# Eight weight blocks held in the gather ring's place, and experts chosen in two lots of heads

## What was changed

Eight of the 12 blocks of `hyb_w_in` are loaded once, at the start, into the columns of `work` that the gather ring uses later, and both tiles' projections read them there. The other four stream as before. Each of the first eight gathers waits until tile 1's projection has read the kept block in its place. For tile 0 of layer 0 alone, the choosing after the lists is a function `select` on four heads: it runs once after the first eight lists and once after the last eight, and the gathers of the first 64 experts wait for the first lot only.

```diff
+        kept = []
+        kept_landed = [sem(f"kept_landed{i}") for i in range(RING)]
+        def keep(r, view, chunks, cols):
+            if r == len(kept):
+                kept.append((view, chunks, cols))
+            return "kept", r
+        def kept_flat(r):
+            _, chunks, cols = kept[r]
+            return work[:, r * SLOT:r * SLOT + chunks * cols]
...
         def slot_wait(pe, n):
+            if isinstance(n, tuple):
+                pe.wait_ge(kept_landed[n[1]], 16)
+                return
             pe.wait_ge(w_landed[n % SLOTS], 16 * (n // SLOTS + 1))
...
-                slots = [(weights(block(k, n0), per, wn), k) for k in range(0, chunks, per)]
+                slots = []
+                for k in range(0, chunks, per):
+                    r = n0 // wide * (chunks // per) + k // per
+                    slots.append((keep(r, block(k, n0), per, wn) if r < keeps else weights(block(k, n0), per, wn), k))
...
-        def route(layer, t, beside=None):
+        def route(layer, t, beside=None, halved=False):
+            lots = [range(0, EH // 2), range(EH // 2, EH)] if halved else [range(EH)]
...
-            routed[layer, t] = experts_ready.plan()
+            routed[layer, t] = [experts_ready.plan() for _ in lots]
...
+                def select(lot, ready):
+                    h0, n_heads = lot[0], len(lot)
+                    lists, picks = slice(2 * h0, 2 * (h0 + n_heads)), slice(h0 * TOP, (h0 + n_heads) * TOP)
...
+                    e.scalar_tensor_tensor(expert[:, t, picks], p0, float(NK), p1, ALU.mult, ALU.add
+                                           ).then_inc(experts_ready.sem, 1)
+                    if ready < routed[layer, t][-1]:
+                        e.wait_ge(experts_ready.sem, ready)
...
                 for b in range(4):
                     made[b + 1]("dve", e)
                     key_units[b].wait_emptied(e)
                     top16(halves[4 * b:4 * b + 4])
+                    for lot, ready in zip(lots, routed[layer, t]):
+                        if lot[-1] == 2 * b + 1:
+                            select(lot, ready)
...
-        feed_forward(0, [0], enter_hybrid)
+        feed_forward(0, [0], enter_hybrid, halved=True)
...
+            for r, (view, _, _) in enumerate(kept):
+                sp.dma_start(kept_flat(r), view).then_inc(kept_landed[r], 16)
             for n, (view, chunks, cols) in enumerate(stream):
...
-                if n % P == 0:
-                    pool.wait_ge(experts_ready.sem, ready)
+                if n % (P // len(ready)) == 0:
+                    pool.wait_ge(experts_ready.sem, ready[n % P * len(ready) // P])
...
                 if n >= RING:
                     pool.wait_ge(*freed(n - RING))
+                else:
+                    pool.wait_ge(*given_back["kept", n])
```

More of the change, by code:

```diff
@@ L298, in blocks_of @@
             return block
+        kept = []
[7 more added lines that the diff above has]
+            return work[:, r * SLOT:r * SLOT + chunks * cols]
         def slot_ap(n):
+            if isinstance(n, tuple):
+                return kept_flat(n[1]).rearrange("p (c n) -> p c n", c=kept[n[1]][1])
             _, chunks, cols = stream[n]
@@ L407, in project, with project_parts @@
             stage(pe=pe, points=points, **{engine: other})
-        def project_parts(xT, w, chunks, cols, empty, engine, tiles, first=None):
+        def project_parts(xT, w, chunks, cols, empty, engine, tiles, first=None, keeps=0):
             per, wide = blocking(chunks)
@@ L1006, in enter_hybrid @@
             units = [turns.take() for _ in range(2)]
-            project_pe, project_act, _, _ = project_parts(hT, a["hyb_w_in"], DC, EVEN_COLS, empty_even, "act", [1])
+            project_pe, project_act, _, _ = project_parts(hT, a["hyb_w_in"], DC, EVEN_COLS, empty_even, "act", [1],
+                                                            keeps=RING)
             def dve(e):
@@ L1050, in hybrid @@
                 project_pe, project_act, _, emptied = project_parts(hT, a["hyb_w_in"], DC, EVEN_COLS, empty_even, "act",
-                                                                    tiles, first)
+                                                                    tiles, first, RING)
                 def rotate_behind(e):
@@ L1225, in top16, with take_point @@
                     end_round()
+                def take_point():
+                    if not halved:
+                        rest.pop(0)("dve", e)
+                def select(lot, ready):
+                    h0, n_heads = lot[0], len(lot)
+                    lists, picks = slice(2 * h0, 2 * (h0 + n_heads)), slice(h0 * TOP, (h0 + n_heads) * TOP)
+                    n = n_heads * TOP
+                    link(e.tensor_copy(best_f[:, lists, :], best_at[:, lists, :].bitcast(U32)))
+                    take_point()
+                    cf = key_scores.rearrange("p n k -> p (n k)")[:, 0:n_heads * 64].rearrange("p (h m) -> p h m", h=n_heads)
+                    b4 = best[:, lists, :].rearrange("p (h s) k -> p h s k", s=2)
+                    for at, i0, ni, nj in ((0, 0, 1, 16), (16, 1, 3, 8), (40, 4, 4, 4), (56, 8, 8, 1)):
+                        link.add(e.tensor_tensor(
+                            cf[:, :, at:at + ni * nj].rearrange("p h (i j) -> p h i j", i=ni),
+                            b4[:, :, 0, i0:i0 + ni].unsqueeze(3).to_broadcast([P, n_heads, ni, nj]),
+                            b4[:, :, 1, 0:nj].unsqueeze(2).to_broadcast([P, n_heads, ni, nj]), ALU.add))
+                    link.wait()
+                    top16([(cf[:, j, :], top[:, h0 + j, :], top_at[:, h0 + j, :].bitcast(U32)) for j in range(n_heads)],
+                          [] if halved else [rest.pop(0) for _ in range(5)])
+                    at = top_at.rearrange("p n k -> p (n k)")[:, picks].bitcast(I32)
+                    p0, p1 = pick[0][:, picks], pick[1][:, picks]
+                    at_f, eight, four = place[:, picks], eighth[:, picks], quarter[:, picks]
+                    row, col = hi[:, picks], lo[:, picks]
+                    link.add(e.tensor_scalar(p0.bitcast(I32), at, 3, None, ALU.arith_shift_right))
+                    link.add(e.tensor_scalar(p1.bitcast(I32), at, 2, None, ALU.arith_shift_right))
+                    link(e.tensor_copy(at_f, at))
+                    link.add(e.tensor_copy(eight, p0.bitcast(I32)))
+                    link(e.tensor_copy(four, p1.bitcast(I32)))
+                    link(e.tensor_scalar(row, eight, -1.0, 0.0, ALU.add, ALU.max))
+                    link(e.scalar_tensor_tensor(row, four, -6.0, row, ALU.add, ALU.max))
+                    link(e.scalar_tensor_tensor(row, at_f, -48.0, row, ALU.add, ALU.max))
+                    link.add(e.tensor_scalar(eight, row, 8.0, 8.0, ALU.mult, ALU.add))
+                    link(e.tensor_scalar(four, row, 4.0, 24.0, ALU.mult, ALU.add))
+                    link(e.scalar_tensor_tensor(col, row, 16.0, eight, ALU.mult, ALU.min))
+                    link(e.scalar_tensor_tensor(four, row, 48.0, four, ALU.add, ALU.min))
+                    link(e.tensor_tensor(col, col, four, ALU.min))
+                    link(e.tensor_tensor(col, at_f, col, ALU.subtract))
+                    take_point()
+                    f4 = best_f[:, lists, :].rearrange("p (h s) k -> p h s k", s=2)
+                    oh3 = onehot[:, 0:n * TOP].rearrange("p (a i) -> p a i", i=TOP)
+                    oh4 = onehot[:, 0:n * TOP].rearrange("p (h k i) -> p h k i", h=n_heads, k=TOP)
+                    for s, (where, found) in enumerate(((row, p0), (col, p1))):
+                        link(e.tensor_tensor(oh3, where.unsqueeze(2).to_broadcast([P, n, TOP]),
+                                             iota16[:, :].unsqueeze(1).to_broadcast([P, n, TOP]), ALU.is_equal))
+                        take_point()
+                        link(e.tensor_tensor(oh4, oh4, f4[:, :, s, :].unsqueeze(2).to_broadcast([P, n_heads, TOP, TOP]),
+                                             ALU.mult))
+                        take_point()
+                        link(e.tensor_reduce(found, oh3, AX.X, ALU.add))
+                        take_point()
+                    if layer:
+                        link(e.tensor_scalar(p1, p1, float(layer * NK * NK), None, ALU.add))
+                    e.scalar_tensor_tensor(expert[:, t, picks], p0, float(NK), p1, ALU.mult, ALU.add
+                                           ).then_inc(experts_ready.sem, 1)
+                    if ready < routed[layer, t][-1]:
+                        e.wait_ge(experts_ready.sem, ready)
@@ L1412, in finish_experts, with feed_forward @@
             stage(pe=part("pe"), act=part("act"), dve=dve)
-        def feed_forward(layer, tiles, beside=None):
+        def feed_forward(layer, tiles, beside=None, halved=False):
             norm(X, H, D, a["ffn_norm"][layer:layer + 1, :], tiles)
@@ L1418, in feed_forward @@
             for t in tiles:
-                route(layer, t, beside)
```

(3 more changed lines are left out.)

## The computation

```python
def even_mixer(h, ...):             # h (256, 1024)
    proj = h @ w_in                 # 2760 columns, split into queries, keys, values
    ...
    return o @ w_out

def peer_ffn(h, w_q, sub_keys, u_tab, v_tab):
    q = (xc @ w_q).reshape(t, PEER_HEADS, 2, PEER_QDIM // 2)
    sc = jnp.einsum('thpc,hpnc->thpn', q, sub_keys)
    v_half, i_half = lax.top_k(sc, PEER_TOPK_HALF)              # 16 of 128, twice a head
    cand = (v_half[:, :, 0, :, None] + v_half[:, :, 1, None, :]).reshape(t, PEER_HEADS, -1)
    cand_idx = (i_half[:, :, 0, :, None] * PEER_NKEYS + i_half[:, :, 1, None, :]).reshape(...)
    top_s, pos = lax.top_k(cand, PEER_TOPK)                     # 16 a head
    expert = jnp.take_along_axis(cand_idx, pos, axis=-1)
    g = jax.nn.softmax(top_s, axis=-1)
    act = jax.nn.gelu(jnp.einsum('thkd,td->thk', u_tab[expert], xc), approximate=False)
    return jnp.einsum('thk,thkd->td', g * act, v_tab[expert])
```

## The kernel as it stood

| | before |
|---|---|
| median of 3 runs | 2235.55 us (2234.95 to 2235.57) |
| profiled execution | 2235.28 us, span 2233.6 us |
| mean granted TensorE clock | 0.883 |
| TensorE matmul, busy | 1696.5 us (76%) |
| VectorE, busy | 1482.0 us (66%) |
| ScalarE, busy | 794.5 us (36%) |
| DMA | 761.53 MB, mean 341 GB/s |
| of it the expert gathers | 536.90 MB in 512 gathers |
| of it the main weight queue | 215.45 MB |

### One profiled run, no edit

The page is one execution under the profiler, slowest core; times in us unless marked ns, Lnnn a source line. Parts: engine busy times, 40 slices in busy tenths (PEclk is TensorE's granted clock), DMA queues, the critical chain, the costliest instruction groups (busy, mean ns, idle before and its releaser), DMA issues.

```text
span 2233.6 us, 20605 instructions
## 1 busy us (share of the span) xinstructions
PE 1696.5 (76%) x6478; PEld 1022.7 (46%) x6478; DVE 1482.0 (66%) x3052; ACT 794.5 (36%) x2042; POOL 638.7 (29%) x524
## 2 busy tenths in 40 slices
PE   7687867757777765876788487675767889988988
PEld 3473333622323344332344433563333455667976
DVE  3357776698656678965666896758776454565644
ACT  1212453224324422433352144213554342443532
POOL 0002434344333443543243353426453000000000
PEclk9698988879888887988889788887789999998999
DMA  7268999999999999999999999999999765564542
GB/s 281 94 232 337 417 389 407 420 409 422 403 416 409 401 421 414 405 405 416 395 370 422 386 388 421 416 421 421 366 398 402 273 226 189 218 239 146 180 165 99
DMA packets 108827, 761.53 MB, mean 341 GB/s; under 512 B 13104, under 2 KB 14000, under 8 KB 18608
## 3 DMA queue, kind: packets, MB, share of 16 engines
q0 software_dynamic: 73728, 536.90, 58.8%
q1 hardware_dynamic: 32544, 215.45, 25.2%
q10 hardware_dynamic: 2448, 7.87, 1.0%
HBM read 759.12 MB, written 1.05 MB: 340 GB/s over the span
## 4 chain that ended last, share of the span: by engine, by line
PE 39%; DMA 22%; DVE 20%; ACT 11%; issue 6%; DVEq 1%; PEldq 1%; POOL 0%; ACTq 0%; PEld 0%; SPq 0%; POOLq 0%
DMA sb_work<-in_peer_uv,sb_expert 18%; PE ps_acc L1346 12%; PE bank L437 5%; DVE sb_work L1310 4%; PE bank L1159 4%; DVE sb_x L1318 4%; DMA sb_wring<-in_peer_w_q 2%; PE bank L1832 2%; PE bank L504 2%; ACT L1326 2%; PE bank L505 2%; PE bank L506 2%; PE ps_acc L504 2%; PE ps_acc L506 2%; PE ps_acc L505 2%
## 5 line engine op out<-in xcount | busy, mean ns | idle before, releaser
L1346 PE MATMUL ps_acc<-sb_work,sb_diag 128*128 128x512 f32 x1304 | 705.7, 689 | 326.0 <-ACT sb_diag L1335 285.0
L2328 POOL DMA_INDIRECT sb_work<-in_peer_uv,sb_expert x512 | 634.6, 1239 | 1082.1 <-PE ps_acc L1346 491.7
L1310 DVE CUSTOM_DVE_ANT_0 sb_work<-sb_work,sb_h 128x1024 f32<-128x1024 f32 x512 | 619.5, 1222 | 213.5 <-DMA sb_work<-in_peer_uv,sb_expert 200.1
L1346 PEld LDWEIGHTS ps_acc<-sb_work,sb_diag 128*128 128x128 f32 x1304 | 270.7, 220 | 704.5 <-issue 694.9
L1318 DVE SCALAR_TENSOR_TENSOR sb_x<-sb_work,sb_weight,sb_x 128x1024 f32<-128x1024 f32 x186 | 238.1, 1280 | 82.5 <-ACT sb_weight L1327 82.5
L1326 ACT ACTIVATE sb_dots<-sb_dots 128x1 f32<-128x1 f32 x512 | 102.2, 200 | 502.3 <-DVE sb_dots L1310 473.2
L498 DVE TENSOR_TENSOR sb_work_r<-sb_wring,sb_work_r 128x2048 fp32r<-128x2048 f32 (+1 forms) x76 | 138.1, 1840 | 127.9 <-ACT sb_work_r L491 127.8
L437 PE MATMUL bank<-sb_wring,sb_hT 128*128 128x512 f32 (+2 forms) x392 | 160.6, 570 | 26.2 <-DVEq L281 19.5
L491 ACT CAST sb_work_r<-sb_wring 128x2048 fp32r<-128x2048 f32 (+1 forms) x76 | 115.2, 1545 | 124.7 <-PE ps_acc L506 44.9
L1327 ACT ACTIVATE sb_weight<-sb_dots,sb_share 128x1 f32<-128x1 f32 x512 | 150.7, 294 | 16.6
L1159 PE MATMUL bank<-sb_hT,sb_wring 128*128 128x128 f32 x1024 | 125.3, 287 | 24.2 <-DMA sb_wring<-in_peer_w_q 21.5
(11 more groups left out here) (317 smaller groups left out, 2073.0 us busy)
## 6 DMA issues: line engine op xcount, KB each, us to landing
sb_wring<-in_w_mix SPq DMA_DIRECT2D x36, 1024.0 KB, 8.9
sb_wring<-in_peer_w_q SPq DMA_DIRECT2D x32, 1024.0 KB, 12.8
sb_wring<-in_w_gate SPq DMA_DIRECT2D x32, 1024.0 KB, 4.9
sb_wring<-in_hyb_w_in SPq DMA_DIRECT2D x20, 1024.0 KB, 5.0
sb_wring<-in_w_up SPq DMA_DIRECT2D x16, 1024.0 KB, 4.8
sb_wring<-in_w_down SPq DMA_DIRECT2D x16, 1024.0 KB, 4.8
sb_wring<-in_mla_w_uq SPq DMA_DIRECT2D x12, 768.0 KB, 9.9
sb_wring<-in_hyb_w_out SPq DMA_DIRECT2D x8, 1024.0 KB, 6.3
```

Source lines behind the costliest of these rows:

```text
L1310: e.tensor_tensor_reduce(u, u, h[:, t, :], 1.0, 0.0, ALU.mult, ALU.add, dots[:, i:i + 1]).then_inc(dot_ready, 1)
L1346: last = e.matmul(ps_acc[:, b * 512:(b + 1) * 512], diag[:, number % DIAGS, :], ring[:, n % RING, D + b * 512:D + (b + 1) * 512], start=k ...
L2328: pool.indirect_dma_start(ring[:, n % RING, :], None, a["peer_uv"], bass.IndirectOffsetOnAxis(ap=expert[:, t, n % P:n % P + 1], axis=0)).t ...
```

## A guess before measuring

From the first gathered expert row on, the DMA engines were taken to bound the kernel. The saturated flow starting at 210 instead of 222 us gains 12 us, the only gain counted: 2224 us expected, between 2215 and 2232 us.

## Measured

The kernel needs nearly the same time, 0.36% less.

| | before | after |
|---|---|---|
| median, runs side by side | 2234.95 us (15 runs, 2224.95 to 2242.08) | 2225.97 us (15 runs, 2220.22 to 2233.68) |
| ratio after to before | | 0.9964 (95%: 0.9952 to 0.9976) |
| profiled execution, span | 2235.28 us, 2233.6 us | 2227.20 us, 2225.5 us |
| VectorE, busy | 1482.0 us | 1487.1 us |
| DMA | 761.53 MB | 753.14 MB |

The ratio is a gain of 0.0036 x 2235 = 8.0 us, between 5.4 and 10.7 us (the two medians alone lie 9.0 us apart).

What follows compares the result with a forecast made beforehand.

Steps and rivals of the forecast that it cites:

- The first lot ready at 168 us, the second at 195: Choosing of tile 0's experts in halves: first lot ready near 168 us, second ending near 195 us, 2 us later than before.
- the way to a slower kernel: Strongest counter-case: consumers, not bytes, pace the rows, and VectorE's doubled short operations cost 5 us; 2240 us; slower 0.05.
- The other half of that way: Within the strongest counter-case: the head start is lost again because the consumers of the rows, not their bytes, set the pace.
- The DMA idles until a row is used up, and the ninth gather starts at 210 us: After the choosing: early transfers landed near its end, DMA then idle; ninth gather at 210 us, against 211.74 us before.
- 12 us gained: At the start of the gathered rows: the saturated flow begins at 210 instead of 222 us, gaining 12 us.
- The saved 8 MB are worth nothing more: Projection weights no longer read twice, 8 MB: they lie before the saturated flow, so they add no further gain.

## Afterwards

### Why the prediction was nearly right, and where it missed

**The main cause.** The kernel took 0.9964 of the time before (0.9952 to 0.9976), 8.0 us less, because the first rows of gathered experts are fetched while the DMA has room, behind the choosing and the projection, and so 4.1 MB more of the work is done when the DMA becomes the limit. The first gather starts at 169.6 instead of 193.3 us; between 156 and 235 us the DMA moved 22.9 MB and was spared 8.4 MB of weights that had stayed on the chip, against 27.2 MB before. The stretch after it runs at 0.405 MB a us in both kernels, so 4.1 MB are 10.2 us, inside the measured 5.4 to 10.7 us. Three variants bear this out. With the choosing in two lots but no weight block kept, 2.0 MB were ahead and the gain was 4.9 us (1.8 to 8.1). With the whole change but the fifth to eighth gather held back until the second lot, 4.3 MB were ahead and the gain was 11.0 us (7.6 to 14.6). With the blocks kept but the choosing in one piece nothing was ahead, and the gain was 1.6 us, with an interval that holds zero.

**The first lot ready at 168 us, the second at 195: held.** The first gather started at 169.6 us, the second lot's experts were written at 195.8 us. The two lots take VectorE 15.6 and 15.8 us, 31.4 us in all against 26.4 us in one piece. The second lot did end later than the choosing in one piece, as forecast (2 us; measured 195.8 against 193.0 us), but not on the path, so this was not paid. The end of the stage in which tile 0's experts are chosen is set by TensorE's projection of tile 1 beside it: its last result is copied at 195.14 us before and 195.69 us after, and only then ScalarE's exponential runs, for which VectorE had waited 3.94 us before and waits 1.63 us after. The stage ends 0.55 us later, and tile 1's projection had started 0.54 us later. This is also why the way to a slower kernel, 5 us of doubled operations on the path, did not come: the operations were doubled (5.0 us), the path was another. The other half of that way, that the use of the rows and not their bytes sets the pace, came for a short while: from 200 to 225 us VectorE was busy for 24.4 of 25 us, against 15.1 us in the same stretch before; after that the DMA was the limit again.

**The DMA idles until a row is used up, and the ninth gather starts at 210 us: held.** It started at 208.8 us; from 205 to 210 us the DMA moved nothing. The gathers and output weights were to have landed near the end of the choosing (195.8 us); they had landed by 203 us, still ahead of the ninth gather, so this cost nothing.

**12 us gained: the term mis-sized.** The prediction let the saturated flow of rows start at 222 us before the change and at 210 us after it. The 222 us fit the trace, partly by luck: eight gathers and four weight blocks are 12.6 MB and not 12, but 1.0 MB of the weights had landed when the first gather started, and the DMA moved 11.7 MB from 193.3 to 222.3 us. The 210 us were the miss: the flow was not saturated from the ninth gather on. That gather was issued at 208.76 us and its bytes began to move at 210 us, the tenth waited 1.22 us for a used place, and the DMA moved 290 GB/s from 210 to 215 us, where it had 429 before. From 215 to 225 us it moved 383 GB/s against 421; there its engines were fully busy and GpSimd waited for no place until 222 us, so what slowed it is not shown. Against 421 GB/s the two are 0.65 and 0.38 MB, 2.5 us. Twelve less 2.5 is 9.5, near the 10.2 us of the byte count and inside the 5.4 to 10.7 us measured. The forecast of 2224 us lies 2 us under the median of 2226 us; by the gain it was half too large again, 12 for 8.

**The saved 8 MB are worth nothing more: right alone, wrong as a statement on the change.** With the blocks kept and the choosing in one piece the kernel gained 1.6 us (from 3.8 faster to 0.9 slower), and the DMA stood empty from 180 to 190 us. But with the choosing in two lots and nothing kept, 8.4 MB of weights and 8.4 MB of rows want the DMA at once: the two 0.4 MB weight blocks then took 13.4 us to land instead of 3.1, tile 1's projection ended 5.2 us later (its last copy at 200.9 instead of 195.7 us), and with it the first use of a row; 4.9 us were left of the gain. By bytes ahead, 2.0 of 4.1 MB, the kept blocks are about half of the gain: they keep the projection's weights and the gathers out of each other's way. The times alone do not show that share, as 4.9 us (1.8 to 8.1) and 8.0 us (5.4 to 10.7) overlap. The prediction saw that they would share the DMA, and put no time on it.

That a row and a weight block slow each other agrees with the Trainium skill, "DMA: Bandwidth & Descriptors", section "Queues, rings and completion order": each DMA engine takes turns between the queues that have work for it, packet by packet. The trace agrees: with the choosing in two lots and nothing kept, the queue of the gathers and that of the weights moved 238 packets and 1.70 MB each from 178 to 186 us, so in these 8 us the weights had half of the DMA.

**Left open.** Whether four late rows are better than eight early ones: 11.0 (7.6 to 14.6) and 8.0 us (5.4 to 10.7) overlap, and the two were not timed side by side. It is also open why the DMA moved fewer bytes from 215 to 225 us with its engines busy. The cause of the drift between executions of one kernel was not tried.

### What to carry to other kernels

Where a long saturated flow follows a slack stretch, count the bytes that are ahead when the flow becomes full, not the time by which its first transfer starts earlier: 23.7 us of head start were 4.1 MB, and the ring of eight places was the cap. Freeing a link that has room bought nothing measurable by itself (8.4 MB, ratio 0.9993, 0.9983 to 1.0004), but by the byte count it let the gathers move in without starving TensorE of weights. Before pricing added work on an engine, look at what ended the stage: here VectorE already waited 3.94 us for ScalarE, and ScalarE for TensorE.

### What the runs showed of the hardware that was not expected

Runs of one and the same kernel with the same start drift apart in the saturated stretch: two traces of the kernel before agree within 0.8 us up to the 33rd gather (0.2 us at it) and differ by 4.1 us at the 49th and by 9.9 us at the last (406 against 404 GB/s from 235 to 1700 us). A gain of 8 us is therefore not read from two traces' ends, but from many runs, or from the first gathers, where the scatter is small.

When two queues wanted the DMA at once, they had equal numbers of packets and not of bytes: from 193 to 199 us of the kernel with two lots and nothing kept, 241 packets of gathers carried 1.71 MB, and 242 of weights, part of them the small last blocks, 0.83 MB.

With one core at work the loads from HBM reached 429 GB/s in a 5 us window and held 413 GB/s from 300 to 600 us before the change. The Trainium skill, "DMA: Bandwidth & Descriptors", section "Bandwidth", has 425 GB/s for a single 16 MB transfer with the pair's other core idle; the 413 and 429 GB/s of this trace lie on either side of it.
